# Top-k selection on VectorE: all rounds ahead of the RWKV stage, and a threshold with a count of ties for the mask

### What is the reference?

```python
score = einsum('bth,bths->bts', wi, relu(dots))         # A: an indexer scores every key for every token
score = where(admissible, score, -inf)
_, sel = lax.top_k(score, topk)                         # the topk best keys; 128 in the prompt, 129 in the sample
...                                                     # softmax attention over the selected keys only
s = s * w_t + (s @ a_t) b_t + v_t k_t                   # B: RWKV-7 state update, chunked into matrix products
y, new_buf = causal_dwconv(cg * xin, buf, conv_w)       # C: gated short convolution
h = a_t * h + u_t                                       # D: RG-LRU scan
```

### What does the change do?

All seventeen rounds now stand ahead of the RWKV stage: ten where they were, seven behind `lru`, and behind them the whole making of the mask. `small_ready`, which lets GpSimd store small outputs, is still raised before the seven. Nothing of the selection is left in `rwkv`.

The rounds work on a copy, `m.work`, so the scores stay. The mask is made otherwise: the eighth value of the last round (the first, for the sample's seventeenth) is the threshold. The columns above it are selected; of the columns equal to it, as many from the left as are still missing, for which a running count (`tensor_tensor_scan`) is compared with 128 or 129 less the number above. A chain's last MATCH_REPLACE8, no longer needed, falls away.

The memory map makes room: `m.work`, `m.eq` and `m.pre` are new, and a region used in the stage (`R1B`) and the small tiles `m.top8` lie elsewhere. The diff, with the removed calls of the old `select` in one piece:

```diff
-    CW = 1152 + T
-    Z0, R1B = R1, R1 + 7 * TP + CW
+    Z0, R1B = R1, R1 + 9 * TP
...
-    m.bias, m.score = ([view(at + a, w) for a, w in zip(m.chain_at, m.chain_w)] for at in (X0 + 6 * T, R1 + 7 * TP))
+    CW = 1152 + T
+    m.bias, m.score, m.work, m.eq, m.pre = (
+        [view(at + a, w) for a, w in zip(m.chain_at, m.chain_w)] for at in (X0 + 6 * T, R1 + 7 * TP, R1 + 7 * TP + CW, R2, R2 + CW))
...
-    m.top8 = [view(SM0 + 500 + 8 * k, 8) for k in range(4)]
-    assert TAIL + 672 <= R2 + 12288 and 7 * TP + CW <= 8 * DM
+    m.top8, m.cnt = [view(TAIL + 672 + 8 * k, 8) for k in range(4)], [view(TAIL + 704 + 2 * k, 2) for k in range(4)]
+    assert TAIL + 712 <= R2 + 12288 and 2 * CW <= 6 * TP and 7 * TP + 2 * CW <= 8 * DM
...
         lru(l)
         dve.drain().then_inc(s["small_ready"], 1)
+        select_rounds(7)
+        finish_selection()
...
-        quarters = iter(range(4 * 10, 4 * 16))
-
-        def select(n):
-            for _ in range(n):
-                selection_quarter(*divmod(next(quarters), 4))
...
-            select(1)
...
-            select(1 + g)
...
-        select(2)
...
-        select(2)
...
-        select(2)
...
-        select(3)
...
-        select(2)
...
-            select(1)
...
-        select(4)
...
-        select(2)
...
-        finish_selection()
...
-    TAKEN = -3e38
-
     def start_selection(l):
         dve.drain()
         dve.wait_ge(s["s_score"], nth(l, "s_score", 1))
+        for c, (rows, _) in enumerate(CHAINS):
+            dve.tensor_copy(m.work[c][rows], m.score[c][rows])
+        dve.drain()
 
     def selection_round(r):
 
-        chains = [(c, rows) for c, (rows, topk) in enumerate(CHAINS) if 8 * r < topk]
-        for c, rows in chains:
-            dve.max(m.top8[c][rows], m.score[c][rows])
-        dve.drain()
-        for c, rows in chains:
-            left = CHAINS[c][1] - 8 * r
-            if left < 8:
-                dve.memset(m.top8[c][rows, left:8], 3e38)
-                dve.drain()
-            dve.match_replace(m.score[c][rows], m.top8[c][rows], m.score[c][rows], TAKEN)
-        dve.drain()
...
+        for c, (rows, topk) in enumerate(CHAINS):
+            if r <= (topk - 1) // 8:
+                dve.max(m.top8[c][rows], m.work[c][rows])
+        dve.drain()
+        for c, (rows, topk) in enumerate(CHAINS):
+            if r < (topk - 1) // 8:
+                dve.match_replace(m.work[c][rows], m.top8[c][rows], m.work[c][rows], -3e38)
+        dve.drain()
 
     def finish_selection():
 
-        selection_round(16)
         for c, (rows, topk) in enumerate(CHAINS):
-            ts(m.bias[c][rows], m.score[c][rows], TAKEN, NEG, ALU.is_gt, mul)
-        dve.drain()
+            last = (topk - 1) % 8
+            thr = m.top8[c][rows, last:last + 1]
+            ts(m.work[c][rows], m.score[c][rows], thr, None, ALU.is_gt)
+            ts(m.eq[c][rows], m.score[c][rows], thr, None, ALU.is_equal)
+        dve.drain()
+        for c, (rows, topk) in enumerate(CHAINS):
+            dve.tensor_reduce(m.cnt[c][rows, 0:1], m.work[c][rows], AX.X, add)
+            dve.tensor_tensor_scan(m.pre[c][rows], m.const("ones")[rows].broadcast_to([rows.stop, m.chain_w[c]]), m.eq[c][rows],
+                                   0.0, mul, add)
+        dve.drain()
+        for c, (rows, topk) in enumerate(CHAINS):
+            ts(m.cnt[c][rows, 1:2], m.cnt[c][rows, 0:1], -1.0, float(topk), mul, add)
+        dve.drain()
+        for c, (rows, topk) in enumerate(CHAINS):
+            stt(m.pre[c][rows], m.pre[c][rows], m.cnt[c][rows, 1:2], m.eq[c][rows], ALU.is_le, mul)
+        dve.drain()
+        for c, (rows, topk) in enumerate(CHAINS):
+            tt(m.pre[c][rows], m.pre[c][rows], m.work[c][rows], add)
+        dve.drain()
+        for c, (rows, topk) in enumerate(CHAINS):
+            ts(m.bias[c][rows], m.pre[c][rows], 1.0, -NEG, sub, mul)
+        dve.drain()
+
         for c in range(3):
             w = m.chain_w[c]
             tt(m.bias[c][:, w - P:w], m.bias[c][:, w - P:w], m.const("causal"), add)
```

More of the change, by code:

```diff
@@ L2167, in selection_round @@
         dve.drain()
-        for c, rows in chains:
-            left = CHAINS[c][1] - 8 * r
-            if left < 8:
-                dve.memset(m.top8[c][rows, left:8], 3e38)
-                dve.drain()
-            dve.match_replace(m.score[c][rows], m.top8[c][rows], m.score[c][rows], TAKEN)
-        dve.drain()
-    def selection_quarter(r, q):
-        if q % 2 == 0:
-            dve.drain()
[L2180 to L2185, removed]
+        for c, (rows, topk) in enumerate(CHAINS):
+            if r < (topk - 1) // 8:
+                dve.match_replace(m.work[c][rows], m.top8[c][rows], m.work[c][rows], -3e38)
```

### What did one profiled run look like?

How to read it: one execution, slowest core, us unless ns; L and a number is a source line. 1 busy time by engine, 2 the same in 40 slices (tenths; PEclk the granted TensorE clock), 3 DMA queues, 4 the chain that set the end, 5 groups by cost and what they waited for, 6 DMA issues and landing times.

```text
span 1572.5 us, 22256 instructions
## 1 busy us (share of the span) xinstructions
PE 1249.3 (79%) x8296; PEld 780.3 (50%) x8296; DVE 675.3 (43%) x1379; ACT 342.5 (22%) x798; POOL 163.7 (10%) x224
## 2 busy tenths in 40 slices
PE   5989996975897198999399899968678925999960
PEld 2566776943444144444156677868344522444420
DVE  0035996866144201111363469977642341111108
ACT  1134231213222011111133422211322211111110
POOL 0030025013000200000201000520210011000011
PEclk9988998986798599999699799989789957999985
DMA  6094111016530358888812021200437014888853
GB/s 243 21 396 185 64 45 44 4 53 174 193 135 1 140 199 315 333 327 344 301 48 74 14 67 54 68 5 4 130 113 311 0 41 160 332 328 329 329 202 138
DMA packets 67918, 246.30 MB, mean 157 GB/s; under 512 B 8723, under 2 KB 29363, under 8 KB 58675
## 3 DMA queue, kind: packets, MB, share of 16 engines
q1 hardware_dynamic: 48736, 177.17, 30.6%
q0 software_dynamic: 14048, 50.00, 8.9%
q10 hardware_dynamic: 5042, 17.90, 2.8%
HBM read 194.39 MB, written 52.87 MB: 157 GB/s over the span
## 4 chain that ended last, share of the span: by engine, by line
PE 52%; issue 21%; DVE 7%; DMA 6%; POOL 4%; ACT 3%; POOLq 3%; SPq 3%; DVEq 2%; ACTq 0%
PE ps L1203 13%; PE ps L805 9%; PE ps L1220 7%; PE ps L1166 7%; PE ps L652 7%; DMA arena<-in_w_dn 2%; SPq L447 1%; POOLq L523 1%; PE ps L1040 1%; DMA arena<-in_wa 1%; POOL rows_in L591 1%; SPq L444 1%; PE ps L1135 1%; DMA arena<-in_wout 1%; DVE arena L2479 1%
## 5 line engine op out<-in xcount | busy, mean ns | idle before, releaser
L1275 ACT ACTIVATE arena<-ps 128x512 f32<-128x512 f32 (+14 forms) x358 | 155.5, 469 | 738.5 <-PE ps L672 162.7
L672 PE MATMUL ps<-arena 128*128 128x272 f32 x1088 | 261.6, 400 | 0.0
L1203 PE MATMUL ps<-arena 128*128 128x512 f32 x512 | 229.8, 601 | 5.9 <-DMA arena<-in_w_dn 3.5
L672 PEld LDWEIGHTS ps<-arena 128*128 128x128 f32 x1088 | 209.2, 194 | 50.8 <-issue 5.5
L805 PE MATMUL ps<-arena 64*64 64x64 f32 (+3 forms) x4016 | 157.4, 240 | 36.3 <-DVE arena L1941 24.2
L805 PEld LDWEIGHTS ps<-arena 64*64 64x64 f32 x4016 | 142.6, 141 | 50.2 <-DVE arena L1941 24.7
L1203 PEld LDWEIGHTS ps<-arena 128*128 128x128 f32 x512 | 97.8, 192 | 132.7 <-issue 132.3
L1220 PE MATMUL ps<-arena 128*128 128x512 f32 x256 | 120.9, 616 | 19.5 <-DVE arena L2479 19.5
L652 PE MATMUL ps<-arena 128*128 128x512 f32 (+1 forms) x256 | 106.0, 574 | 22.2 <-DMA arena<-in_wa 19.0
L2475 DVE TENSOR_TENSOR arena<-arena,ps 128x256 f32<-128x256 f32 x32 | 13.5, 423 | 230.5 <-ACT arena L1593 230.5
L1166 PE MATMUL ps<-arena 128*128 128x512 f32 x256 | 112.4, 594 | 0.0
(11 more groups left out here) (344 smaller groups left out, 1324.5 us busy)
## 6 DMA issues: line engine op xcount, KB each, us to landing
arena<-in_w_gu SPq DMA_DIRECT2D x32, 2048.0 KB, 7.8
arena<-in_w_dn SPq DMA_DIRECT2D x32, 1024.0 KB, 10.8
arena<-in_wf SPq DMA_DIRECT2D x34, 512.0 KB, 3.7
arena<-rows_in SPq DMA_DIRECT2D x32, 512.0 KB, 3.3
rows_out<-arena ACTq DMA_DIRECT2D x32, 512.0 KB, 6.0
rows_in<-arena POOLq DMA_DIRECT2D x12, 1024.0 KB, 24.3
arena<-in_cache_v POOLq DMA_DIRECT2D x64, 128.0 KB, 2.7
arena<-in_cache_k SPq DMA_DIRECT2D x64, 128.0 KB, 2.8
```

What stands on the lines that cost most here:

```text
L672: mm = pe.matmul(ps[:, 2 + 2 * h + n % 2, 0:HALF], m.wf[n % 3][:, c, :], m.xT[:, c, h * HALF:h * HALF + HALF], start=c == 0, stop=c == KC - 1)
L1203: mm = pe.matmul(ps[:, 3, :], m.xgT[:, c, :], m.w_gu[k][:, c, :], start=c == 0, stop=c == KC - 1)
L1275: return act.activation(out, in_, ACT.Copy)
```

### How fast was the old version?

| | |
|---|---|
| median of 3 runs | 1572.11 us (1571.87 to 1574.14) |
| profiled execution | 1574.14 us, its span 1572.5 us |
| mean granted TensorE clock | 0.885 of full speed |
| busy: TensorE, VectorE, ScalarE, GpSimd | 1249.3, 675.3, 342.5, 163.7 us |
| MAX8 of all rounds in `columns` and the last (L2166), 512 columns | 20 times, 692 ns |

### What was predicted before the run?

TensorE bounds the kernel; VectorE's work counts only ahead of the masks. Added 44.35 us a layer, less idle 10.3 and 11.7, gives +66.7; 1572.11 + 66.7 = 1638.8 us, range 1631 to 1647.

### Faster or slower?

New time over old: 1.0392, so slower.

| | before | after |
|---|---|---|
| median | 1571.99 us (1569.75 to 1574.14, 4 runs) | 1634.09 us (1631.62 to 1634.43, 4 runs) |
| profiled execution | 1574.14 us, span 1572.5 | 1633.86 us, span 1632.1 |
| mean granted TensorE clock | 0.885 | 0.874 |

The ratio is 1.0392, with a 95% interval from 1.0373 to 1.041. The changed kernel is slower by 62.1 us in the medians; the spans of the two profiled executions differ by 59.6. The prediction was +66.7.

A forecast was written before the change was run, and what follows sets the result against it.

The forecast's parts named there:

- what bounds the start: Before the first masks: added VectorE work delays them, covered only by idle time of 10.3 and 11.7 us.
- the stage gives nothing back: Inside the RWKV stage: removing selection and old ending returns 0, with up to 4.4 us a layer kept for the range.
- The release of `s_y`: At `select(2)`, 2.36 us on the chain: `spread(0)` also needs TensorE's `s_y`, so removing the selection returns 0.
- rounds and ending: Ahead of the stage, per layer: rounds 26.8 us at 4.60 a full round, new ending 16.25 us.
- The four copies: Scores into `work`, ahead of the stage: 1.3 us with drain, +0.9 a layer after the absorbed wait.
- one wait for ScalarE: Behind the copies: a VectorE wait of 0.41 us takes in 0.4 us of their cost.
- no blocking by GpSimd for MAX8 and MATCH_REPLACE8: Rounds beside GpSimd's second convolution: neither engine slows the other, 0 added.
- The rival with blocked ports: Rounds beside GpSimd's second convolution: the engines exclude each other, some 22 us more, up to 1661; chance 0.02.
- VectorE's work in front of the rounds was taken as fixed: Ahead of the moved rounds: no term for changed durations; the masks come +34.05 and +32.65 us later.
- TensorE's idle time: Ahead of the masks in layer 0: TensorE waits some 46 us instead of 11.7.

The follow-up runs named there:

- experiment 5: The changed kernel with the copies of the three prompt chains made earlier, right behind their scores: 1636.5 us, ratio 1.0411 to the kernel before.
- experiment 4: The kernel before with rounds 10 to 13 moved ahead of the RWKV stage: 1582.13 us, ratio 1.0065.

### Why was the prediction right, and which of its steps missed?

**Right: what bounds the start.** The stage begins when the masks do, and what stands between `lru` and `rwkv` is paid in full beyond the idle time. Two rounds vanish in that time, four exceed it by 15.6 us in both layers together, six rounds with the last one and the old ending by 42.0.

**Right: the stage gives nothing back.** It was to stay within 1 us of 77.3; it took 76.56 us in layer 0, and in layer 1 75.57 against 75.88. The release of `s_y` was read rightly from ScalarE's timeline: the 2.36 us of `select(2)` on the chain became 2.45 us of waiting.

**Right: rounds and ending.** 4.60 us a round as read; 26.86 for all rounds (26.8 expected), 16.0 for the ending (16.25). Within the ending the eight comparisons took 2.96 with the drain (2.9 expected), sums and scans 284.12 − 278.29 = 5.8 (6.0), the one-column operations 0.32 (0.4). The four copies took 1.24 as assumed, and one wait for ScalarE did take part of them in.

**Right: no blocking by GpSimd for MAX8 and MATCH_REPLACE8.** The timeline of GpSimd in the changed kernel, where its second convolution now runs beside the rounds:

```profile
250.69 1.57 POOL L521 TENSOR_SCALAR arena<-arena 128x512 f32<-128x512 f32 x1 [0.17 <-issue]
252.23 1.57 POOL L523 TENSOR_SCALAR arena<-arena 128x512 f32<-128x512 f32 x1
```

VectorE's round above, at 248.47 to 253.07, has its undisturbed 4.60 us, and GpSimd's operations have theirs, 1.57. The rival with blocked ports fell, and with it the 22 us that the rule would have added.

**Missed: VectorE's work in front of the rounds was taken as fixed.** The sum gave the masks +34.05 and +32.65 us; the stretch up to them grew by 31.3 and 30.7, together 62.0 instead of 66.7. The missing term is the contention between VectorE and GpSimd ahead of `lru`'s end. In layer 0 the four two-input operations gave back 7.84 − 6.05 = 1.8, the two scans and the tiny copy behind them 0.5, so 2.3 us. In layer 1 it is 1.8 + 0.2 = 2.0: 4.3 of the 4.7 us. The rest is a stall of 0.31 us ahead of a MATCH_REPLACE8 (at 206.36) that only the kernel before had in that layer, and small differences in the rounds and the ending. The prediction looked at contention only for the operations that it moved, and not for those whose neighbours the copies changed, through TensorE's longer wait and lower clock (experiment 5). That the phase is the cause, and not the new place of the buffers, follows from experiment 5, which keeps the memory map and has the long operations again.

**Missed: TensorE's idle time.** 46 us were expected ahead of the masks, 36.94 were found. The products that come before (`bar`) started later, at 248.37 instead of 245.16, and took until 257.1. Their columns came later: ScalarE's last copies wait for GpSimd's first convolution and began at 246.85 instead of 243.19. The products end long before the masks begin, so this changed nothing in the sum. I had counted the idle time from their old end: measured from the MEMSET, that end moved by 6.0 us, and the masks came 2.8 us earlier than in the sum.

**Not explained.** The two profiled executions differ by 59.6 us where the stretches up to the masks say 62.0. 1.3 us of that is an earlier start in the execution after, before any changed instruction; 1.1 us are the two stages. Neither has a cause in the change that the traces show; these parts differ from execution to execution by as much (experiment 4).

### What carries over to other kernels?

Work that fills the gaps of an engine that isn't the bound is free there, and costs its whole length when it stands in one piece ahead of the engine that is: find the wait that covers it, and subtract only that. A microsecond added far ahead can change more than its own engine: here it lengthened a wait of TensorE, a lower clock followed for four microseconds, GpSimd started 2.5 us later, and its operations met VectorE's otherwise than before, which was worth some 2 us a layer. When the start of a stage waits for short work of a slow engine, and the waiting engine is idle, try that work on the waiting engine; where that engine has no idle time left, as behind this change, the same move costs.

### What did the runs show of the hardware?

Whether a two-input VectorE operation and a GpSimd operation meet was decided here by microseconds, and so was which of them paid. A 128x1088 `tensor_tensor` took 1.29 us alone and 2.37 beside GpSimd's 512-column one (L1842, before). In the kernel after, GpSimd's `tensor_scalar` began while VectorE's L1850 ran (233.41 to 235.60), L1852 followed without a gap, and GpSimd paid. Its timeline there:

```profile
234.62 3.53 POOL L523 TENSOR_SCALAR arena<-arena 128x512 f32<-128x512 f32 x1 [0.17 <-issue]
```

Beside MATCH_REPLACE8 and MAX8 the same operation took 1.57. Here it ends at 238.15, which is 1.35 us behind the end of VectorE's L1852 (236.80), and so a little less than one undisturbed length. In the kernel before, the operation in that place took 2.41.

The VectorE operations that lengthened here have two inputs (L1842, L1847, L1849, L1851, the scans), but for one tiny copy behind the scans (0.43 us instead of 0.17). MAX8 and MATCH_REPLACE8, with one input, showed their undisturbed times wherever they ran beside GpSimd in these timelines. The Trainium skill, SBUF — State Buffer, § Who interferes with whom, says the same: an instruction of VectorE with two SBUF inputs contends with a GpSimd instruction that reads SBUF, and one with a single input outside the 2-port modes doesn't. The traces agree in both points, 2.37 against 1.29 us for the one kind and 0.68 us in either company for MATCH_REPLACE8 of 512 columns.

A scan with a broadcast first input (L2170) took 1.22 us for 512 columns, 0.95 for 384 and 0.68 for 256: about 2.1 ns a column and 0.14 us fixed, worked out from the first and the last.
